# A two-layer hybrid decoder trunk on eight cores: seven block products for 27 of the 32 output projections, down weights cast from DRAM to DRAM, and the first powers ahead of later casts

## The chip, the cores and the metric

The kernel runs on the 8 cores of one Trainium2 chip. Every core computes 4 of the 32 sequences, all cores run the same program, and they exchange nothing. The time is the device time of the slowest core, in microseconds (us), a median over runs. A core has TensorE (PE, matmuls; PEld is its weight load), VectorE (DVE), ScalarE (ACT), GpSimd (POOL) and SyncE (SP), which here only issues DMAs. SP and POOL each have a DMA queue; the DMAs of both run on the same 16 DMA engines. A DMA that changes the type (f32 to bf16, a "cast") is issued by POOL.

## What is computed

Two layers over 2048 tokens of width 1024, with a mixer and a feed-forward network (FFN) in each:

```
for i in (0, 1):
    hn = rms_norm(h, mix_norm[i])
    if i == 0:   # mixer A
        z = hn @ a_w_in + a_b_in                 # 1792 columns
        attn = sliding_window_attention(...)     # 8 heads, window 128
        conv = conformer_conv(...)               # GLU, causal depthwise 31, LN, silu
        h = h + concatenate([attn, conv]) @ a_w_out
    else:        # mixer C
        z = hn @ c_w_in                          # 1536 columns
        pool = multiscale_pool(...); sgu = chunked_spatial_gating(...)
        h = h + concatenate([pool, sgu]) @ c_w_out
    hn = rms_norm(h, ffn_norm[i])
    h = h + (silu(hn @ w_gate[i]) * (hn @ w_up[i])) @ w_down[i]   # D_FF = 2816
out = rms_norm(h, final_norm)
```

Both output projections are products of a 512-token tile (512 x 1024, bf16) with a 1024 x 1024 weight.

## The kernel before

**Tiles and phases.** A core takes its 8192 tokens in 16 tiles of 512 (four blocks `b` of 128). That makes 32 mixers (`mixer[0]` to `mixer[31]`: A of tile 0, A of tile 1, C of tile 0, A of tile 2, ...) and 32 FFNs (`ffn[0]` ...: layer 0 of tile 0, layer 0 of tile 1, layer 1 of tile 0, ...). Mixer 0 runs alone. Then **phase** n runs FFN n with mixer n+1 woven into it, so that PE always has matmuls of one while the other waits for DVE, ACT or POOL.

**What sets the order.** Each engine's program is written by `walk`, which reads a table of tokens (ORDER_0 for mixer 0; ORDER_A and ORDER_C for a phase with an A or a C mixer; ORDER_A0 for phases 0 and 2, in which the FFN weights of a layer are used for the first time; ORDER_C0 and ORDER_C1 for phases 1 and 3; ORDER_F and ORDER_T at the end) and emits, for its engine, the tokens it knows. So the table is the order of every engine's queue, and semaphores tie the engines.

**Tokens.** FFN: `g.f`, `u.f` are gate and up products of the 22 slices of D_FF (8 matmuls each on PE); `th.f` (ACT, silu part) and `st.f`, `tt.f` (DVE) read them from PSUM; `d.i` are the eight down products of 22 matmuls (`rs.i` adds them to h). From phase 3 on the down product is already made of seven block products, `s.0` to `s.13` of 11 matmuls each. `wg.j` (DVE, `gain_F`) multiplies a freshly cast gate/up slab by the norm's gain, `kF.j` (SP, `keep`) stores it to DRAM for the later tiles. `LF.k` and `LM.k` load the next weight slab into a ring: ringF has five slots of 1 MB for the FFN, ringM three for the mixer. A slot is free when PE has finished with its slab and its store has landed (`free_F`, `free_M`). Mixer A: `q k v ga gg` input projection, `S` scores, `sm mx ex ey pn` softmax (DVE and ACT), `tp xt tr xs` transposes, `P xo` values, `c xc la pq l2 l3 xl` convolution and LayerNorm. Mixer C: `z vv uu`, `pl pw sg`. Each mixer ends with the output projection `o.0` to `o.7` (`proj_out`: half of the columns, block b, 8 matmuls of 128 x 512 over the 8 slices of the concatenated input: catA holds the first four, catB the last four), `ro.i` (DVE, `resid`: h += product), `so.i` (ACT, squares), `s2 p2` (mean square, power -1/2 on POOL), `nf` (ACT, scaled row), `tf gf` (transposed into hnTF). The next FFN begins when `gf.3` is done.

**The start.** `fc.0` to `fc.3` (`first_cast`) cast the first weight slabs, `fx.1` loads the next tile of x, `sa sx pa ns tn gn` is the first norm with its powers `pa` on POOL, `wm` the gain on the mixer's weights, `q.0` the first product.

**Down weights.** In phases 0 and 2 each of the six down slabs of a layer is cast from the input `wsrc` into a ringF slot, used from there, and stored to `dscr`; phases 1 and 3 read `dscr` to form the sums of weights (`tscr`).

Of the kernel before, what the change touches and what calls it, by code (L numbers as in the profile page):

```python
# [18 lines left out]
NB = 4  # L19
EPS = 1e-5  # L20
SLAB = 4096
RF = 5
RM = 3
JT = 5
NPH = 4
# [38 lines left out]
ta.6 sq.2 ta.7 s.10 sq.3 gf.2 s.11 rs.10 s.12 rs.11 LF.17 LF.18 gf.3 s.13 rs.12 rs.13 LF.19 LF.20
# [3 lines left out]
q.0 sr.0 gz ca.0 ca.1 ca.2 sr.1 sv.0 pf.0 q.1 sr.2 sv.1 pf.1 sr.3 sv.2 pf.2 q.2 xq.0 sv.3 pf.3 xq.1 q.3 xq.2 k xq.3  # L68
LM.0 v xk ga.0 xv LM.1 gg.0 xa.0 S.0 xg.0 wg.0 g.0 sm.0 gl.0 ga.1 th.0 mx.0 gg.1 xa.1 st.0 ex.0 S.1 LM.2 u.0 ey.0 xg.1
ga.2 pn.0 kF.0 g.1 tt.0 gl.1 gg.2 th.1 xa.2 st.1 wg.1 u.1 xg.2 gl.2 g.2 LF.0 tt.1 ga.3 th.2 st.2 gg.3 xa.3 u.2 xg.3  # L70
LM.3 sm.1 gl.3 tp.0 kF.1 g.3 xt.0 tt.2 sh.0 mx.1 wg.2 u.3 th.3 st.3 ex.1 tr.0 tt.3 LF.1 S.2 g.4 fi.0 xs.0 ey.1 sm.2
sto.0 sh.1 u.4 th.4 mx.2 P.0 kF.2 lx.0 g.5 xo.0 st.4 ex.2 tt.4 pn.1 S.3 th.5 c.0 ey.2 sh.2 st.5 sm.3 wg.3 u.5 LM.4
pn.2 g.6 LF.2 tt.5 sh.3 tp.1 th.6 S.4 mx.3 xt.1 u.6 st.6 ex.3 g.7 kF.3 tt.6 sm.4 ey.3 tr.1 wg.4 u.7 mx.4 xs.1 th.7 g.8
pn.3 LF.3 ex.4 ey.4 S.5 st.7 P.1 tt.7 u.8 th.8 sm.5 xo.1 g.9 st.8 kF.4 tt.8 mx.5 wg.5 u.9 th.9 st.9 ex.5 tp.2 LF.4 S.6
tt.9 g.10 pn.4 xt.2 ey.5 u.10 sm.6 th.10 g.11 mx.6 kF.5 tr.2 st.10 th.11 wg.6 u.11 tt.10 xs.2 ex.6 st.11 S.7 xc.0 LF.5
g.12 ey.6 tt.11 fi.1 P.2 th.12 u.12 fi.2 sto.1 xo.2 lx.1 st.12 sto.2 c.1 lx.2 kF.6 tt.12 fi.3 tp.3 xc.1 LM.5 g.13
sto.3 xt.3 lx.3 pn.5 wg.7 u.13 th.13 sm.7 tr.3 LF.6 c.2 st.13 xs.3 tt.13 mx.7 g.14 LM.6 xc.2 ex.7 P.3 u.14 th.14 xo.3
st.14 ey.7 g.15 tt.14 kF.7 c.3 th.15 st.15 tp.4 xc.3 LM.7 LM.8 wg.8 u.15 xt.4 pn.6 g.16 LF.7 tt.15 la.0 tr.4 th.16
u.16 xs.4 la.1 pq.0 g.17 st.16 kF.8 pq.1 tt.16 l2.0 wg.9 u.17 th.17 l2.1 la.2 P.4 LF.8 st.17 g.18 pq.2 xo.4 tt.17 l2.2
# [1960 lines left out]
```

## Time and profile before

| | us |
|---|---|
| median of 3 runs (5297.44 to 5329.75) | 5301.31 |
| the profiled execution, slowest core | 5300.16 |
| its span, core 0 | 5298.6 |
| spans of the eight cores | 5265.6 to 5298.6 |
| PE busy (96% of the span) | 5065.4 |
| DVE busy (53%) | 2815.5 |
| ACT busy (36%) | 1894.3 |
| POOL busy (15%) | 775.5 |

The page's section 2 cuts the span into 40 slices of 132 us. PE stands at 4, 7, 7 tenths in the first three, at 8 in slice 6 (`4779989999...`), and at 9 in all the others. Section 4 follows the chain that ended last: PE is 85% of it, DMA 7%, DVE 3%. The mean granted TensorE clock of the cores is 0.983 to 0.985.

### The profile page before, as it was taken

How to read it: one execution, taken by the hardware profiler on the slowest of the kernel's cores; microseconds unless marked ns; L12 is line 12 of the kernel's file. 1: busy time of each engine (PE TensorE's matmuls, PEld its weight loads, DVE VectorE, ACT ScalarE, POOL GpSimd, SP SyncE). 2: the span in 40 equal slices, each digit the busy share in tenths (PEclk: the TensorE clock that was granted, in tenths of full speed). 3: DMA queues.
4: the chain of work that ended last, by engine and by line, in shares of the span. 5: the costliest groups of instructions: out<-in, count | busy, mean ns of one | idle time of the engine just before them, and what ended most of it. 6: DMA issues, size and time to landing. Idle time of an engine off the chain costs nothing.

```text
span 5298.6 us, 84188 instructions; the slowest of 8 cores (5265.6 to 5298.6 us)
## 1 busy us (share of the span) xinstructions
PE 5065.4 (96%) x26734; PEld 2386.3 (45%) x26946; DVE 2815.5 (53%) x5230; ACT 1894.3 (36%) x4073; POOL 775.5 (15%) x1100
## 2 busy tenths in 40 slices
PE   4779989999999999999999999999999999999999
PEld 2334434444444444444444444444444444444444
DVE  5545445654656455465645546455554645545444
ACT  2422323333333433333343333334333433333231
POOL 1101100111111111111111111111111111111101
PEclk8889999999999999999999999999999999999999
DMA  8698897776777777777777766777777677777655
GB/s 197 154 201 235 202 222 248 222 246 214 228 221 224 234 216 236 224 214 224 236 226 222 239 224 201 230 231 232 226 235 229 194 235 224 239 219 232 208 160 207
DMA packets 547809, 1167.52 MB, mean 220 GB/s; under 512 B 362673, under 2 KB 368689, under 8 KB 449842
## 3 DMA queue, kind: packets, MB, share of 16 engines
q1 hardware_dynamic: 507554, 1076.63, 65.3%
q0 software_dynamic: 39824, 85.48, 8.2%
q8 instruction: 229, 3.75, 0.3%
q14 instruction: 202, 1.65, 0.1%
HBM read 1019.89 MB, written 95.42 MB: 210 GB/s over the span
## 4 chain that ended last, share of the span: by engine, by line
PE 85%; DMA 7%; DVE 3%; SPq 2%; issue 2%; ACT 1%; POOL 0%; DVEq 0%; ACTq 0%; POOLq 0%
PE psum L589 84%; DMA ringF<-tscr 2%; DMA hnTM<-arena 1%; DMA ringF<-wsrc 1%; SPq L1967 1%; DVE ringF L1237 1%; DMA tscr<-ringF 1%; ACT arena L1003 1%; ACT hnr L1003 0%; DVE small L1434 0%; SPq L1854 0%; DVE ringF L1233 0%; PE psum L864 0%; DMA wscr<-ringF 0%; DMA G<-arena 0%
## 5 line engine op out<-in xcount | busy, mean ns | idle before, releaser
L589 PE MATMUL psum<-hnTF,ringF 128*128 128x512 bf16 x11264 | 2526.9, 381 | 56.4 <-DVE ringF L1237 43.5
L589 PEld LDWEIGHTS psum<-hnTF,ringF 128*128 128x128 bf16 x11264 | 1082.3, 98 | 1355.3 <-issue 124.6
L1003 ACT ACTIVATE th<-psum 128x512 f32<-128x512 f32 x762 | 453.2, 595 | 1576.8 <-PE psum L589 1559.9
L589 PE MATMUL psum<-ringF,actb 128*128 128x512 bf16 x4240 | 953.8, 380 | 35.0 <-DMA ringF<-wsrc 19.0
L1241 DVE SCALAR_TENSOR_TENSOR th<-th,psum 128x512 f32<-128x512 f32 x704 | 483.3, 687 | 584.6 <-ACT th L1003 581.7
L589 PEld LDWEIGHTS psum<-ringF,actb 128*128 128x128 bf16 x4356 | 423.4, 98 | 541.2 <-issue 46.4
L1003 ACT ACTIVATE junk<-h 128x512 bf16<-128x512 f32 x512 | 321.1, 627 | 799.1 <-POOL h L1704 315.6
L1233 DVE TENSOR_TENSOR actb<-psum,th 128x512 bf16<-128x512 f32 x704 | 486.0, 690 | 199.2 <-PE psum L589 177.3
L589 PE MATMUL psum<-hnTM,ringM 128*128 128x512 bf16 x2144 | 487.4, 383 | 12.1 <-DVE ringM L1237 10.9
L1704 POOL TENSOR_TENSOR h<-h,th 128x512 f32<-128x512 f32 x232 | 294.7, 1286 | 1028.7 <-ACT th L1003 787.5
L1241 DVE SCALAR_TENSOR_TENSOR h<-psum,h 128x512 f32<-128x512 f32 x314 | 211.7, 690 | 433.1 <-PE psum L589 400.2
L589 PEld LDWEIGHTS psum<-hnTM,ringM 128*128 128x128 bf16 x2144 | 210.4, 99 | 266.8 <-issue 22.4
L1233 DVE TENSOR_TENSOR h<-psum,h 128x512 f32<-128x512 f32 x256 | 176.4, 691 | 248.5 <-PE psum L589 248.2
L1658 POOL TENSOR_TENSOR stat<-stat,col_mh 128x1 f32<-128x1 f32 x320 | 173.0, 552 | 902.6 <-DVE stat L1241 802.6
L589 PE MATMUL psum<-ringM,hnTM 128*128 128x512 bf16 (+1 forms) x1504 | 255.0, 326 | 10.3 <-DMA hnTM<-arena 4.4
L589 PE MATMUL psum<-ringM,catB 128*128 128x512 bf16 x1011 | 262.6, 380 | 0.7
L589 PE MATMUL psum<-ringM,catA 128*128 128x512 bf16 x988 | 258.3, 380 | 3.0 <-ACT catA L1003 1.1
L1733 POOL DMA_DIRECT2D G<-arena x256 | 140.3, 560 | 464.9 <-DVE arena L1241 464.7
L589 PEld LDWEIGHTS psum<-ringM,hnTM 128*128 128x128 bf16 x1536 | 129.8, 98 | 135.7 <-issue 14.6
L1003 ACT ACTIVATE hnr<-h,stat 128x1024 bf16<-128x1024 f32 x128 | 146.4, 1147 | 93.4 <-DMA hnTF<-hnr 77.6
L1241 DVE SCALAR_TENSOR_TENSOR th<-psum,th 128x512 f32<-128x512 f32 x116 | 80.3, 692 | 178.4 <-PE psum L589 176.7
L1003 ACT ACTIVATE arena<-h,stat 128x1024 bf16<-128x1024 f32 x128 | 142.6, 1140 | 72.9 <-DMA hnTM<-arena 56.8
(121 smaller groups left out, 3807.1 us busy)
## 6 DMA issues: line engine op xcount, KB each, us to landing
ringF<-wscr SPq DMA_DIRECT2D x330, 1024.0 KB, 6.9
ringM<-wscr SPq DMA_DIRECT2D x210, 1024.0 KB, 6.0
ringF<-dscr SPq DMA_DIRECT2D x91, 1024.0 KB, 6.5
ringF<-tscr SPq DMA_DIRECT2D x87, 1024.0 KB, 5.8
out<-h SPq DMA_DIRECT2D x64, 512.0 KB, 5.5
ringF<-wsrc POOLq DMA_DIRECT2D x31, 1024.0 KB, 20.0
h<-x POOLq DMA_DIRECT2D x60, 512.0 KB, 6.2
wscr<-ringF SPq DMA_DIRECT2D x27, 1024.0 KB, 11.5
```

The source lines that it names most:

```text
L589: return e.matmul(o, lhsT=lhsT, rhs=rhs, start=start, stop=stop)
L1003: return e.activation(out=o, in_=in_, func=func, **kw)
L1233: return e.tensor_tensor(out=o, in0=a, in1=b, op=op)
L1237: return e.tensor_scalar(out=o, in0=a, scalar1=s1, scalar2=None, op0=op0)
L1241: return e.scalar_tensor_tensor(out=o, in0=a, scalar=s, in1=b, op0=op0, op1=op1)
L1658: return e.tensor_tensor(out=o, in0=o, in1=col_mh[:], op=ALU.pow)
L1704: e.tensor_tensor(out=hs, in0=hs, in1=th[p][:], op=ALU.add).then_inc(sem["po_ta"], 1)
L1733: e.dma_start(out=G[q * 32:q * 32 + 32, i * 4:i * 4 + 4, 8:136], in_=gluS[i * 32:i * 32 + 32, :, q, :]).then_inc(sem["shG"][i], 16)
L1967: e.dma_start_transpose(out=hnT_F[:, b, :, :], in_=hnrow[b % 2][:]).then_inc(sem["turn_f"][b], 16)
```

## The change

Three parts go in together.

1. **Output projections of mixers 5 to 31 (JW = 5) by seven block products.** With the 512 tokens cut in two (blocks 0, 1 and blocks 2, 3), the inner size in two (catA, catB) and the columns in two, the product is made of seven products of sums (the tokens `y.0` to `y.13`, 4 matmuls each, one per block p of the half) in place of eight. New on DVE: `y1` to `y4`, sums of the inputs, and `ry.2` to `ry.13`. New on ACT: `yc.0`, `yc.1`, which copy the first product to `ysum`. New on POOL: `yt.0` to `yt.7`, which add `ysum` into h. The sums of weights are formed once (`wo`, `ko` in the phases with mixers 3 and 4), kept in `oscr`, and loaded as 2.5 slabs in place of one. `osum` and `ysum` lie in the arena where the convolution has its buffers, so ORDER_A has the convolution and its LayerNorm earlier (`c.1` after u.8 where it was after g.15), and `y` begins after u.20 where `o` began after s.4. In ORDER_C `y` begins after u.8, where `o` did, with gate and up products between.
2. **Down weights.** `cd.0` to `cd.5` (POOL) cast a layer's six down slabs from `wsrc` straight into `dscr`: for layer 0 after the last `f0` cast of mixer 0, for layer 1 in phase 1. Phases 0 and 2 then load them like any other slab. ORDER_A0 is written anew: `wg.j` stands two or more slices ahead of the product that reads the slab, `kF.j` right behind it, and `o` follows `d.7` where it stood between d.5 and d.6.
3. **First powers.** POOL's wait for the constants moves from ahead of `fc.0` to ahead of the first power; `fc.2`, `fc.3` and `fx.1` follow the powers; `fc.1` waits for x.

The core of the diff:

```diff
-fc.0 fc.1 fc.2 fc.3 fx.1 sa.0 gz ca.0 ca.1 ca.2 sa.1 sx.0 pa.0 sa.2 sx.1 pa.1 sa.3 sx.2 pa.2 ns.0 sx.3 pa.3 ns.1 tn.0
+fc.0 fc.1 sa.0 gz ca.0 ca.1 ca.2 sa.1 sx.0 pa.0 sa.2 sx.1 pa.1 sa.3 sx.2 pa.2 ns.0 sx.3 pa.3 fc.2 fc.3 fx.1 ns.1 tn.0
...
+    prep_o = {3: 0, 4: 1}
+    oB = [8 * min(j, JW) + 14 * max(0, j - JW) for j in range(len(mixer) + 1)]
...
+                def product_out(i):
...
+                    o, p = divmod(i, 2)
...
+                    elif i in (4, 5):
+                        e.wait_ge(sem["ac_yc"], 2 * m + i - 3)
+                    elif i >= 6:
+                        e.wait_ge(sem["dv_ro"], rB[j] + i - 5)
...
+                    for k in range(4):
+                        if o in (0, 3):
+                            lhs = catA[:, p, k, :]
+                        elif o in (1, 5):
+                            lhs = catB4[:, p, k, :]
+                        elif o == 2:
+                            lhs = osum[:, p, k, :]
+                        elif o == 4:
+                            lhs = catA[:, p + 2, k, :]
+                        else:
+                            lhs = catB4[:, p + 2, k, :]
+                        ins = mm(bank(4 + i % 4), lhs, w[:, o % 2 * 4 + k, :], k == 0, k == 3)
...
+                def first_product(p):
+                    e.wait_ge(sem["pe_o"], oB[j] + p + 1)
...
+                    act(ysum[p], bank(4 + p), AF.Copy).then_inc(sem["ac_yc"], 1)
...
+                    if o == 1:
+                        e.wait_ge(sem["po_yt"], 8 * m + p + 1)
+                        ins = tt(h11, pb, h11, ALU.add)
+                    elif o == 2:
+                        tt(h12, pb, h12, ALU.add)
+                        ins = tt(h22, pb, h22, ALU.add)
...
+                    hs = h[t % 3][:, b, half * 512:half * 512 + 512]
+                    e.tensor_tensor(out=hs, in0=hs, in1=ysum[p], op=ALU.add).then_inc(sem["po_yt"], 1)
...
+            def cast_down(l, j):
+
+                key = ("dn%d" % l, j)
+                o, i = cast_in(key, down_part(l, j // 3, j % 3 * 8, slab_width(key) // 512))
+                e.dma_start(out=o, in_=i).then_inc(sem["caD%d" % l], 16)
...
-            e.wait_ge(sem["dv_c0"], 1)
```

How the change moves instructions is shown at three places. A row is line, operation, output<-input, shape and how many in a row; x with three numbers is a DMA's shape.

**POOL, the start of the program, before.** ringM and ringF are weight slots, wsrc the f32 weights, h<-x the second tile, stat the powers.

```order
L1655 UNCONDITIONAL_BRANCH [waits barrier_Pool_Activation_PE_DVE_SP_gather]
L1781 DMA ringM<-wsrc 128x4x1024 [waits dv_c0]
L1781 DMA ringM<-wsrc 128x2x1024
L1781 DMA ringM<-wsrc 128x4x1024 [waits caM0]
L1781 DMA ringF<-wsrc 128x4x1024 [waits caM1]
L1661 DMA h<-x 128x1024 x4
L1658 TENSOR_TENSOR stat<-stat,col_mh 128x1 [waits dv_sx] x4
```

The same place after the change:

```order
L1804 UNCONDITIONAL_BRANCH [waits barrier_Pool_Activation_PE_DVE_SP_gather]
L1951 DMA ringM<-wsrc 128x4x1024
L1951 DMA ringM<-wsrc 128x2x1024 [waits in_x]
L1807 TENSOR_TENSOR stat<-stat,col_mh 128x1 [waits dv_c0,dv_sx]
L1807 TENSOR_TENSOR stat<-stat,col_mh 128x1 [waits dv_sx] x3
L1951 DMA ringM<-wsrc 128x4x1024 [waits caM0]
L1951 DMA ringF<-wsrc 128x4x1024 [waits caM1]
L1810 DMA h<-x 128x1024 x4
```

The four powers moved ahead of two casts, of their waits for earlier casts, and of four loads of x; the first cast waits for nothing.

**PE, the output projection of a C mixer, before.** hnTF,ringF are gate and up products, ringM,catA and ringM,catB the halves of one projection product.

```order
L589 MATMUL psum<-catA,wpool_b 128x512
L589 MATMUL psum<-wst_b,arena 128x128 x4
L589 MATMUL psum<-hnTF,ringF 128x512 x32
L589 MATMUL psum<-ringM,catA 128x512 x4
L589 MATMUL psum<-ringM,catB 128x512 x4
```

The last two rows come eight times in all, 64 matmuls with nothing between. After, in mixer 6 (ringM,arena is the product of `osum`):

```order
L610 MATMUL psum<-hnTF,ringF 128x512 x32
L610 MATMUL psum<-ringM,catA 128x512 x8
L610 MATMUL psum<-ringM,catB 128x512 x8
L610 MATMUL psum<-hnTF,ringF 128x512 x8
L610 MATMUL psum<-ringM,arena 128x512 x8
L610 MATMUL psum<-ringM,catA 128x512 x4
L610 MATMUL psum<-hnTF,ringF 128x512 x8
L610 MATMUL psum<-ringM,catA 128x512 x4
L610 MATMUL psum<-hnTF,ringF 128x512 x8
L610 MATMUL psum<-ringM,catA 128x512 x8
L610 MATMUL psum<-ringM,catB 128x512 x8
L610 MATMUL psum<-hnTF,ringF 128x512 x8
```

One more row of eight catB matmuls follows: 56 matmuls, with groups of eight gate or up matmuls between them.

**PE, the end of phase 0, before.** ringF,actb is a down product `d`, identb,hnr the transposes `tf` of the next FFN's input, `h 128x128` a constant.

```order
L589 MATMUL psum<-ringM,catA 128x512 x4
L589 MATMUL psum<-ringM,catB 128x512 x4
L589 MATMUL psum<-ringF,actb 128x512 x22
L969 MATMUL psum<-identb,hnr 128x128 x16
L589 MATMUL psum<-ringF,actb 128x512 x22
L969 MATMUL psum<-identb,hnr 128x128 x16
L589 MATMUL psum<-h 128x128 x8
```

After the change, first from the last but one down product on to the first product of the projection:

```order
L610 MATMUL psum<-ringF,actb 128x512 x22
L610 MATMUL psum<-arena,vtok 64x256 x4
L610 MATMUL psum<-ringF,actb 128x512 x22
L825 MATMUL psum<-identb,hnr 128x128 x8
L610 MATMUL psum<-hnr,vtok 64x256 x4
L610 MATMUL psum<-ringM,catA 128x512 x4
L610 MATMUL psum<-ringM,catB 128x512 x4
```

Then from the eighth and last product of the projection on (the six between look like it):

```order
L610 MATMUL psum<-ringM,catA 128x512 x4
L610 MATMUL psum<-ringM,catB 128x512 x4
L1030 MATMUL psum<-identb,hnr 128x128 x32
L610 MATMUL psum<-h 128x128 x8
L610 MATMUL psum<-hnTF,ringF 128x512 x32
```

The last two down products stood between the projection and the transposes; they now stand ahead of the projection, with the last head pair's transposes (`tp.7`, `tr.7`) and values (`P.7`) between, and the transposes follow the projection directly.

## Rows read from the trace of the kernel before

**Rows 1.** Stretches of core 0: us, busy by engine (PE, PEld, DVE, ACT, POOL), PEclk, DMA share, GB/s.

```profile
200.00:400.00 200.00, 161.94 (x915) 75.68 (x919) 105.75 (x248) 59.04 (x150) 21.77 (x34) 0.92 0.87 206
...
600.00:800.00 200.00, 166.80 (x940) 79.56 (x944) 106.79 (x251) 61.54 (x156) 21.41 (x33) 0.94 0.90 223
...
1000.00:5200.00 4200.00, 4176.12 (x21920) 1957.32 (x22096) 2267.89 (x4107) 1550.81 (x3331) 637.19 (x885) 1.00 0.73 223
```

**Rows 2.** Waits of PE over the span: total us, times, longest.

```profile
PE psum L589 <- DVE ringF L1237: 47.9, 20, 4.6
...
PE psum L589 <- DMA ringF<-wsrc: 19.0, 4, 8.8
```

**Rows 3.** Timeline, output projection of a C mixer: start, us, instruction, idle before.

```profile
2134.27 1.03 PE L589 MATMUL psum<-ringM,catA 128*128 128x512 bf16 x4
...
2135.13 1.03 PE L589 MATMUL psum<-ringM,catB 128*128 128x512 bf16 x4
...
2136.26 0.69 DVE L1233 TENSOR_TENSOR h<-psum,h 128x512 f32<-128x512 f32 x1 [1.03 <-PE psum L589]
```

**Rows 4.** Groups by line and shape: busy us, mean ns, idle before.

```profile
L1233 DVE TENSOR_TENSOR h<-psum,h 128x512 f32<-128x512 f32 x256 | 176.4, 691 | 248.5 <-PE psum L589 248.2 <-issue 0.3
...
L1233 DVE TENSOR_TENSOR asum<-actb 128x1024 bf16<-128x1024 bf16 x58 | 40.2, 693 | 8.6 <-DVE actb L1233 5.5
...
L1704 POOL TENSOR_TENSOR h<-h,th 128x512 f32<-128x512 f32 x232 | 294.7, 1286 | 1028.7 <-ACT th L1003 787.5 <-DVE th L1241 241.1
```

**Rows 5.** Timeline: a POOL add that begins beside a DVE add of SBUF operands.

```profile
2032.07 1.70 DVE L1233 TENSOR_TENSOR actb<-asum,actb 128x1536 bf16<-128x1536 bf16 x2 [1.97 <-PE psum L589]
...
2033.28 1.61 POOL L1704 TENSOR_TENSOR h<-h,th 128x512 f32<-128x512 f32 x1 [1.98 <-ACT th L1003]
```

**Rows 6.** The attention part of an A phase, columns as in rows 1.

```profile
2258.00:2306.00 48.00, 48.00 (x273) 21.16 (x272) 42.60 (x88) 22.84 (x76) 8.74 (x16) 1.00 0.74 199
```

**Rows 7.** DVE groups of the A mixer: scores, their maximum, the convolution's read.

```profile
L1233 DVE TENSOR_TENSOR arena<-psum,mask 128x1024 f32<-128x1024 f32 x64 | 78.0, 1218 | 41.3 <-PE psum L589 41.0
L1434 DVE TENSOR_REDUCE small<-arena 128x4 f32<-128x1024 f32 x64 | 77.8, 1215 | 3.4
...
L1233 DVE TENSOR_TENSOR arena<-psum,convb 128x512 f32<-128x512 f32 x64 | 44.1, 689 | 50.1 <-PE psum L589 49.7 <-issue 0.4
```

**Rows 8.** Timeline of the start: the first casts, the norm, its powers, the first product.

```profile
14.39 1.63 POOL L1781 DMA_DIRECT2D ringM<-wsrc  x2 [13.69 <-DVE mask L1563]
...
19.53 0.15 DVE L1237 TENSOR_SCALAR stat<-stat 128x1 f32<-128x1 f32 x1 [0.88 <-ACT arena L1003]
...
30.73 2.12 POOL L1658 TENSOR_TENSOR stat<-stat,col_mh 128x1 f32<-128x1 f32 x4
...
44.74 11.45 PE L589 MATMUL psum<-hnTM,ringM 128*128 128x512 bf16 x40 [7.58 <-DVE ringM L1237]
```

**Rows 9.** Stretch ahead of phase 0, columns as in rows 1.

```profile
150.00:200.00 50.00, 34.88 (x192) 17.61 (x195) 12.67 (x28) 24.74 (x43) 5.09 (x11) 0.74 0.18 48
```

**Rows 10.** POOL's DMA queue from 100 to 150 us: packets, MB, share of 16 engines.

```profile
q0 software_dynamic: 2270, 4.49, 59.3%
```

**Rows 11.** Timeline of phase 0: a gain on DVE, the product behind it, a down product.

```profile
316.90 2.18 DVE L1237 TENSOR_SCALAR ringF<-ringF,cols_s 128x512 bf16<-128x512 bf16 x8
...
319.34 3.16 PE L589 MATMUL psum<-hnTF,ringF 128*128 128x512 bf16 x8 [3.41 <-DVE ringF L1237]
...
382.00 2.72 PE L589 MATMUL psum<-ringF,actb 128*128 128x512 bf16 x6 [8.76 <-DMA ringF<-wsrc]
```

**Rows 12.** Waits of POOL from 0 to 1000 us: total us, times, longest.

```profile
POOL ringF L1668 <- DMA wscr<-ringF: 201.6, 18, 36.5
```

**Rows 13.** Timeline of mixer 0's end: last values, last projection product, `gf.3`.

```profile
160.48 1.49 PE L589 MATMUL psum<-ringM,catA 128*128 128x512 bf16 x3 [1.11 <-ACT catA L1003]
...
174.35 1.03 PE L589 MATMUL psum<-ringM,catB 128*128 128x512 bf16 x4
...
180.26 0.69 DVE L1541 COPY hnTF<-psum 128x1024 bf16<-128x1024 bf16 x1 [0.48 <-PE psum L969]
```

More of the change, by code:

```diff
@@ L231, in slab_width @@
         return 8 * 256
+    if nm[:2] == "oy" and j == 3:
+        return SLAB // 2
     if nm == "cv":
@@ L391, in pieces, with slabs_mixer @@
         return {"pp": 4, "sd": 2 if key[1] in (2, 6, 8) else 1}.get(key[0][:2], 1)
+    prep_o = {3: 0, 4: 1}
+    oB = [8 * min(j, JW) + 14 * max(0, j - JW) for j in range(len(mixer) + 1)]
+    rB = [8 * min(j, JW) + 12 * max(0, j - JW) for j in range(len(mixer) + 1)]
+    def slabs_mixer(j):
+        kind = mixer[j][0]
+        keys = SLABS_A if kind == "A" else SLABS_C
+        return keys if j < JW else keys[:-1] + [("oy%d" % (kind == "C"), i) for i in (1, 2, 3)]
     seqM, base = [], [0]
@@ L396, in build @@
             base.append(len(seqM))
-            seqM += [(key, kind == "C" and t == 0) for key in (SLABS_A if kind == "A" else SLABS_C)]
+            seqM += [(key, kind == "C" and t == 0) for key in slabs_mixer(j)]
     storesF, storesM = [], []
@@ L474, in build @@
         sa_junk = [view(arena, (4 + i * 2) * KB, 1024, BF) for i in range(2)]
+        ysum = [view(arena, 8 * KB + i * 2 * KB, 512, F32) for i in range(2)]
+        osum = view(arena, 12 * KB, 1024, BF).rearrange("p (b k t) -> p b k t", b=2, t=128)
+        catB4 = catB[:].rearrange("p k (b t) -> p b k t", t=128)
         gl_th = view(arena, 12 * KB, 512, F32)
@@ new lines, in out_sum_1, with out_sum_3 @@
+                def out_sum_1(_):
+                    if kind == "A":
+                        e.wait_ge(sem["ac_xo"], 8 * t + 8)
+                        e.wait_ge(sem["ac_xl"], 2 * t + 2)
+                    else:
+                        e.wait_ge(sem["ac_xw"], 4 * t + 4)
+                        e.wait_ge(sem["dv_cb"], 4 * t + 4)
+                    tt(osum, catA[:, 2:4, :, :], catB4[:, 2:4, :, :], ALU.add).then_inc(sem["dv_yx"], 1)
+                def out_sum_3(_):
+                    e.wait_ge(sem["dv_yx"], 4 * m + 1)
+                    a = catA[:, 2:4, :, :]
+                    tt(a, catA[:, 0:2, :, :], a, ALU.subtract).then_inc(sem["dv_yx"], 1)
@@ L1721, in rsqrt_x @@
                 def rsqrt_x(b):
+                    if t == 0 and b == 0:
+                        e.wait_ge(sem["dv_c0"], 1)
                     e.wait_ge(sem["dv_sx"], 4 * t + b + 1)
```

337 lines of the change are left out of this document (224 added, 113 removed).

## The prediction

> **What bounds the kernel now.** I read the stretches first, then the waits of PE, then the timeline where PE waits. From 1000 to 5200 us PE is busy 4176 of 4200 us at full clock (2.4 GHz), DVE 54%, ACT 37%, POOL 15%; so there only fewer PE instructions can bring time, if their places are not taken by waits. In phases 0 and 2 it is otherwise: PE lacks 38 and 33 of 200 us [rows 1]. PE's waits are few: 47.9 us for the gain on a fresh slab and 19.0 us for a cast into ringF, nearly all there [rows 2].
>
> **Seven products.** One product of four matmuls starts 0.86 us after the one before, so a matmul of 512 columns takes 0.216 us [rows 3]. 27 mixers lose 8 of their 64 each: 216 x 0.216 = **-46.7 us**.
>
> The Trainium skill (TensorE: Matmul & The Clock Gate, Part 1) tells of a current limiter that holds a die at 13/16 of the clock once three cores run dense matmuls. All eight are dense here and the rows stay at 0.216 us with a granted clock of 1.00. By that rule it would be about 0.265 us and -57 us, an estimate from the page; the trace disagrees.
>
> DVE takes six more reads of PSUM per mixer at 0.69 us and four sums of 1024 bf16 at 0.69 us, 6.9 us; POOL eight adds at 1.29 us, 10.3 us [rows 4], where phases last some 155 us and DVE stands at 54%, POOL at 15% [rows 1]: no engine becomes full by that. What counts is the relay: product, copy on ACT, add on POOL, add on DVE, next product in the same bank. Follow a C mixer from y.0 at 0. PE: y.0 to y.3 until 3.46, a gate product of eight matmuls (1.73) until 5.18, y.4, y.5 until 6.91, then y.6, which needs `ry.2`. DVE starts 0.27 us after a product's end (0.86 after 2135.13 to 2136.26) [rows 3]; I take 0.15 between other engines. Copy of y.0: 1.13 to 1.82 (as long as a DVE add). `yt.0`: 1.97 to 3.26. `ry.2`: 3.4 to 4.1. Slack 2.8 us. y.8 needs `ry.4` at about 8.1 and starts at 12.1; y.12 needs `ry.8` at 14.5 and starts at 17.3. In an A mixer s.0, s.1 (2.4 us) stand where the C mixer has gate and up products, so its slack is no smaller. So nothing waits by this count. For handoffs that I set too short I take 0.15 us per mixer, **+4 us**; the bound above is one more product's time each, 27 x 0.86 = 23 us, that below is 0. If this cover went, a relay that is late by all of its parts once (0.69 + 1.29 + 0.69) would cost 2.7 us a mixer.
>
> A POOL add that starts beside a DVE add of two SBUF operands took 1.61 us in place of 1.29 [rows 5]. The skill (SBUF — State Buffer) says that such a pair shares a port by an exclusive lock, the second waiting for the whole of the first. By that, `yt.0`, `yt.1` and the sum `y2` in turn put `ry.2` at 5.9 us, still before 6.9; it raises the chance of the first rival, not the sum.
>
> The A phase is tighter: the convolution and LayerNorm move into slices 8 to 12. In the attention stretch DVE is busy 42.6 of 48 us with PE never idle [rows 6]. Between `tt.7` and `tt.12` stand ten gate and up reads (0.69), four convolution reads (0.69), two scores (1.22), two maxima (1.22) [rows 7], and softmax and LayerNorm parts that I put at 12 us by the same spacing: 27 us of DVE, beside PE's ten products of 1.73 plus three of convolution (about 2.0) and attention: 25.4 us. The backlog is some 2 us; a read may be late by 5.2 us (u, g, u) before PE stands. No cost; the bound is a rival.
>
> Weight traffic grows by 1.5 MB per mixer, 40 MB in 1168, on DMA engines at 73% [rows 1]: nothing.
>
> **The start.** The first cast is issued at 14.4, the powers' inputs are ready at 19.5, but POOL does the powers at 30.7, behind waits for casts; PE's first product starts at 44.7 [rows 8]. After, the powers follow their inputs, 30.7 - 19.5 = 11 us earlier, less what the first cast, now in flight beside x, costs x (at most its own 6 us). All behind is a chain of ACT, DVE and PE steps that moves along. I take **-10 us** (-5 to -12).
>
> **Down weights and gains.** Ahead of phase 0, from 150 to 200 us, the DMA engines are 18% busy [rows 9]: 41 us are free. A cast takes 0.593 x 50 / 4.49 = 6.6 us of all engines per MB [rows 10]; the six slabs of 5.5 MB take 36 us. They fit, and leave the ring of phase 0. There a gain of 2.18 us on DVE ends just as PE waits 3.4 us for it, and a down product waits 8.8 us for its cast [rows 11]. DVE is not waiting for data; the gain stands too late in its order, and new ones stand two slices ahead. For that the cast must come earlier: POOL waited 201.6 us for stores [rows 12], and stores now follow the gain at once. Waits of this kind add up, in phases 0 and 2, to 42 us for gains (16 times) and 19 for casts, 61. I take nine tenths, **-55 us**; the bounds are 0 and -61, nearer the full since DVE, not DMA, holds the gain.
>
> **What comes back.** In phases 0 and 2 d.6 and d.7 no longer cover the end. Mixer 0 shows the bare end: from the last product's end (174.35 + 0.86 = 175.2) to `gf.3` done (180.26 + 0.69 = 180.95) 5.7 us, of which the transposes fill 1.7: 4.0 us idle. Ahead of o.0, the last head pair's chain leaves three gaps like the 1.11 us there, 3 us [rows 13]. In phase 2 `wo` puts four bf16 sums of 2048 elements on DVE between the `gf`; by 0.69 us for 1024 each takes 1.4 at most, and the chain gets some 4 us longer. Together 7 + 7 + 4 - 1.5 (a wait that phase 2 has already): **+16.5 us** (8 to 25). `wo` in phase 3 lies between down products: +1.
>
> **Sum.** -46.7 + 4 - 10 - 55 + 16.5 + 1 = -90. The profiled execution took 5300.2, which stands 1 us under the median shown: **5210 us**.
>
> **The rivals.**
> *The relay stalls.* Every mixer loses about what it saves (1.7 us), by port locks and a POOL that does the `ta` adds as well. For: rows 5, three engines in a ring. Against: 2.8 us of slack. 5210 - 4 + 46 = 5252. Chance 0.12.
> *Casts from DRAM to DRAM are slow or block POOL.* Eleven casts would be in flight where at most five were; if POOL must wait for room, the convolution's powers right behind `cd.5` wait too, one cast's 20 us or more in mixer 0, and spilled traffic takes some 20 us in phases 0 to 2. For: no row shows such a cast. Against: 41 us free. 5250. Chance 0.12.
> *The casts change does nothing.* Fresh slabs land too late for the earlier gains, the waits only change their name, and the tails are paid: 5210 + 55 = 5265. For: DMA engines 87 and 90% busy in phases 0 and 2 [rows 1]. Against: 36 us of it leave phase 0. Chance 0.07.
> *Slower.* DVE in slices 8 to 12 of the 13 A phases that have the new order. Each would have to lose 90 / 13 = 7 us for no gain, and 11 us for 1% more (5355); the tally above would have to be wrong by some 10 us in 27. Chance 0.03.
>
> **How the numbers follow.** The forecast has 0.63 (own range 5190 to 5235), the rest 0.03 is small mixtures. The range to 5262 takes in the first two rivals and leaves out the third and fourth, what is under 5190, and the tails of the others, under 2 in 10. A measurement of this kernel can tell about 1% (53 us) from no change; faster by over 1% is under 5248: all of the forecast, half of the first two rivals, some of the rest: 0.79. Within 1%: 0.17. Slower: 0.04.
>
> **What would show it.** PE with 216 matmuls less, and over 99% busy from 1000 us on; no wait on POOL or DVE at ringM,catA, ringM,catB or ringM,arena above 0.5 us. The first power before 24 us, the first product before 38. DMA share from 140 to 190 us near 1. The waits on ringF gains under 8 us in all and none on wsrc; new idle time of 4 us ahead of g.0 of phase 1 and 8 of phase 3. Wrong it is if PE waits about a microsecond in every mixer, if POOL stands behind `cd`, or if the A phase shows waits for DVE.

## The result, and the profile after

| | before | after |
|---|---|---|
| median of 21 runs each, all counted | 5329.75 us | 5289.64 us |
| fastest run | 5297.44 | 5272.51 |
| ratio of the comparable runs | | 0.9954, 95% interval 0.9939 to 0.9968 |
| spans of the eight cores in the profiled execution | 5265.6 to 5298.6 | 5239.5 to 5283.4 |

The change makes the kernel about 24 us faster (17 to 32 by the interval); 90 were forecast. In some executions the granted clock of one die or both is lower for a stretch (0.81, the 13/16 that the prediction set aside, from 2000 us on in the profiled execution of the first run with layer 1's casts left out, core 7), so ratios compare only the others (called comparable here), and stages are read from cores without it.

The busy times of the page, core 6 of after:

```profile
PE 5037.8 (95%) x26730; PEld 2373.8 (45%) x26730; DVE 3065.5 (58%) x5508; ACT 1923.5 (36%) x4127; POOL 1084.9 (21%) x1316
```

The stretches of after, columns as in rows 1:

```profile
150.00:200.00 50.00, 38.15 (x228) 19.62 (x228) 16.64 (x41) 24.30 (x42) 5.09 (x11) 0.83 0.99 145
200.00:400.00 200.00, 170.87 (x968) 82.68 (x966) 107.33 (x249) 67.20 (x165) 22.18 (x36) 0.92 0.79 196
400.00:600.00 200.00, 143.64 (x661) 64.79 (x661) 76.34 (x144) 39.26 (x67) 16.60 (x26) 0.86 0.93 211
600.00:800.00 200.00, 184.07 (x1083) 91.59 (x1082) 110.42 (x264) 70.77 (x167) 24.35 (x42) 0.97 0.85 207
```

The third of them in the kernel before (core 0), which [rows 1] leave out:

```profile
400.00:600.00 200.00, 187.99 (x956) 90.03 (x964) 92.55 (x183) 62.57 (x113) 25.89 (x43) 0.96 0.82 219
```

From 200 to 400 and from 600 to 800 PE is busier than in [rows 1], as forecast. From 400 to 600, which was no part of the forecast, PE is busy 144 us; before it was 188. Equal windows don't hold equal work, so the stages are needed. A phase has 22 first reads of a gate product on DVE (th<-th,psum); the first of them marks the phase's start. The table has the medians over the eight cores of one execution each, in us, worked out from those instructions' start times. The further columns are kernels of the experiments: P1 part 1 alone, out layer 1's casts left out, St the start alone (on the kernel before), and the change with the casts moved (Mv), moved later (La), with two of layer 0's late too (L0), split (Sp) and paced (Pa). The kernels ran on several chips, on which the kernel before took 5304 to 5324 us; the ratios further down compare each with the kernel before on its own chip, the whole spans here don't. Of the columns, out, Sp and Pa are of one chip, and P1, St, La and L0 of another:

```
                 before   after    P1     out     St      Mv      La      L0      Sp      Pa
to phase 0        210.4   204.8   209.6   205.7   203.0   205.8   205.5   206.0   205.5   204.5
phase 0           216.4   201.7   214.7   201.4   215.9   219.4   199.9   198.2   196.9   200.8
phase 1           185.6   237.7   184.4   186.1   184.3   189.0   202.8   200.7   195.9   234.6
phase 2           202.0   186.1   207.4   184.9   199.7   187.5   184.7   185.9   185.3   185.8
phase 3           177.8   182.5   181.9   182.6   177.4   182.8   183.7   179.0   183.5   182.5
phases 4 to 30   4180.4  4133.8  4134.1  4134.9  4178.9  4143.6  4134.7  4135.8  4133.6  4134.4
whole span       5290.5  5267.3  5252.9  5212.1  5279.5  5248.9  5226.1  5222.0  5218.8  5260.6
```

So the change saves 47 us in phases 4 to 30, 31 in phases 0 and 2, 6 at the start, and loses 52 in phase 1 and 5 in phase 3. (Medians of parts don't add up exactly: the whole spans differ by 23.)

The waits of PE over the span of after:

```profile
PE psum L610 <- DVE th L1315: 32.6, 4, 13.0
...
PE psum L610 <- DMA ringF<-dscr: 15.9, 7, 7.0
...
PE psum L610 <- DMA ringM<-wscr: 14.2, 3, 9.6
PE psum L610 <- DMA ringF<-wscr: 12.0, 2, 11.3
PE psum L610 <- DMA G<-arena: 8.9, 2, 8.2
...
PE psum L610 <- DVE ringF L1311: 4.5, 1, 4.5
```

Against [rows 2] the waits for gains on ringF fell from 47.9 to 4.5 us, and the one that is left is mixer 0's; none is for a cast. In their place stand waits for loads, and for `th`. Where they are is shown by the timeline of phase 1 (start, us, instruction, idle before it):

```profile
458.67 3.00 POOL L1823 DMA_DIRECT2D dscr<-wsrc  x4
...
460.53 3.10 SPq L2000 DMA_DIRECT2D ringF<-dscr  x4
...
487.68 3.08 DVE L1307 TENSOR_TENSOR ringF<-ringF 128x1024 bf16<-128x1024 bf16 x4 [15.59 <-DMA ringF<-dscr]
...
491.50 5.29 PE L610 MATMUL psum<-hnTF,ringF 128*128 128x512 bf16 x16 [13.05 <-DVE th L1315]
...
508.14 5.50 PE L610 MATMUL psum<-hnTF,ringF 128*128 128x512 bf16 x16 [11.35 <-DMA ringF<-wscr]
...
520.42 3.08 DVE L1307 TENSOR_TENSOR ringF<-ringF 128x1024 bf16<-128x1024 bf16 x4 [26.88 <-DMA ringF<-dscr]
...
524.25 5.98 PE L610 MATMUL psum<-hnTF,ringF 128*128 128x512 bf16 x16 [10.60 <-DVE th L1315]
```

POOL issues four of layer 1's six casts (`cd`) within 3 us at 458.7. The table has them between slices 12 and 16, but they wait for nothing, and POOL, which has little in its queue, had run ahead to them. Of SP's next four pieces of the down weights (ringF<-dscr), issued from 460.5 to 463.6, the last landed at 487.6, 24 us after its issue. DVE forms the sums of weights from them, in order, ahead of the `st` and `tt` that free PE's banks; so DVE stands 15.6 and 26.9 us, and PE 13.1 and 10.6, with 11.4 for a gate and up slab between (issued at 467.0, landed at 507.9). After each wait the clock is low: 16 matmuls take 5.3 to 6.0 us where by the 0.216 us of [rows 3] they take 3.5. From 480 to 520 the granted clock is 0.69, so for a good part the lower of the two levels, 1.2 GHz; PE had stood for 13 and 11 us there.

```profile
440.00:480.00 40.00, 35.06 (x195) 16.87 (x193) 21.78 (x44) 10.78 (x18) 7.25 (x10) 1.00 1.02 203
480.00:520.00 40.00, 10.80 (x32) 3.85 (x32) 5.34 (x8) 1.19 (x2) 0.00 (x0) 0.69 1.01 186
```

### The profile page after: what moved, and what is told of

Same layout as the page of the kernel before. It is cut to its first block, busy times and chain, and to the rows that moved or that the text cites. A ratio compares the mean times of both kernels' runs of the same rounds, so it can differ in the third digit from the quotient of the medians.

```text
span 5283.4 us, 85916 instructions; the slowest of 8 cores (5239.5 to 5283.4 us)
## 1 busy us (share of the span) xinstructions
PE 5037.8 (95%) x26730; PEld 2373.8 (45%) x26730; DVE 3065.5 (58%) x5508; ACT 1923.5 (36%) x4127; POOL 1084.9 (21%) x1316
## 4 chain that ended last, share of the span: by engine, by line
PE 81%; DMA 10%; DVE 2%; issue 2%; SPq 2%; ACT 1%; POOL 1%; DVEq 0%; ACTq 0%; POOLq 0%
PE psum L610 80%; DMA ringF<-tscr 2%; DMA hnTM<-arena 1%; DMA G<-arena 1%; DMA tscr<-ringF 1%; SPq L2139 1%; DMA ringM<-wscr 1%; DMA ringF<-dscr 1%; POOL h L1922 1%; DMA ringF<-wsrc 1%; ACT hnr L1064 0%; ACT arena L1064 0%; SPq L2019 0%; DVE ringF L1307 0%; ACT junk L1064 0%
## 5 line engine op out<-in xcount | busy, mean ns | idle before, releaser
L610 PE MATMUL psum<-ringF,actb 128*128 128x512 bf16 x4356 | 965.6, 380 | 24.0 <-DMA ringF<-dscr 15.9
L1859 POOL TENSOR_TENSOR h<-h,th 128x512 f32<-128x512 f32 x232 | 305.4, 1332 | 811.9 <-ACT th L1064 527.4
L1922 POOL TENSOR_TENSOR h<-h,arena 128x512 f32<-128x512 f32 x216 | 302.0, 1418 | 603.2 <-ACT arena L1064 450.5
L1307 DVE TENSOR_TENSOR h<-psum,h 128x512 f32<-128x512 f32 x310 | 202.8, 683 | 63.2 <-PE psum L610 60.5
L610 PE MATMUL psum<-ringM,catA 128*128 128x512 bf16 x808 | 202.0, 384 | 2.2 <-ACT catA L1064 2.2
L1064 ACT ACTIVATE arena<-psum 128x512 f32<-128x512 f32 (+2 forms) x174 | 102.2, 596 | 265.5 <-PE psum L610 119.0
L610 PE MATMUL psum<-ringM,catB 128*128 128x512 bf16 x808 | 197.0, 383 | 0.0
```

The source lines that it names most:

```text
L610: return e.matmul(o, lhsT=lhsT, rhs=rhs, start=start, stop=stop)
L1064: return e.activation(out=o, in_=in_, func=func, **kw)
L1307: return e.tensor_tensor(out=o, in0=a, in1=b, op=op)
L1859: e.tensor_tensor(out=hs, in0=hs, in1=th[p][:], op=ALU.add).then_inc(sem["po_ta"], 1)
L1922: e.tensor_tensor(out=hs, in0=hs, in1=ysum[p], op=ALU.add).then_inc(sem["po_yt"], 1)
```

## The experiments

The first theory was that the burst is the fault: four casts at once. Its rivals were that phase 1 has no room for 36 us of DMA work wherever it stands, and that the new order of phase 1 is to blame and not the casts.

**Layer 1's casts paced at their places in the table.**

```diff
-                    steps["cd"] = lambda k: cast_down(1, k)
+                    def paced(k):
+                        e.wait_ge(sem["pe_u"], 22 + 13 + k)
+                        cast_down(1, k)
+                    steps["cd"] = paced
```

> The changed kernel, but each cast of a down slab of layer 1 (cd.0 to cd.5 in phase 1) waits on POOL until PE has finished the up product beside which the table has it (u.12 to u.17), so that the six leave one after the other. Theory 1, the burst: in the changed kernel POOL issued four of them within 3 us at 458.7, because nothing ahead of them in its queue waits, and 4 MB of casts held up the loads of the weight sums, on which DVE and then PE waited (35 us of PE before slice 14). Then the waits on th and on the ringF load in phase 1 go back under 5 us in all, but the same 5.5 MB now meets the loads of the down slabs, so PE waits there rise above the 14 us of the changed kernel: phase 1 takes 205 to 225 us in place of 244, the time 5255 to 5270. Theory 2, the traffic itself is too much wherever in phase 1 it stands: no more than 10 us come back, over 5273. Theory 3, the DMA engines of a DRAM to DRAM cast are not to blame but the new order of phase 1: no change, 5283.

That run gave one comparable time, 5297.2 us (the kernel before took 5311.6 to 5330.7 beside it), and no ratio. The same kernel again:

> The first run of this study again, with each of layer 1's casts held on POOL until PE is at its place in the table (u.12 to u.17 of phase 1). Since casts moved out of phase 1 took it to 189 us, the question is what pacing alone gives. Theory 1 (the burst is the whole cost): phase 1 under 205 us, ratio under 0.990. Theory 2 (phase 1 has no room for 36 us of DMA work, however spread): phase 1 at 215 us or more, ratio over 0.992.

Ratio 0.9916 (0.9891 to 0.9942), whose interval just touches that of the change. The casts did spread (core 1; the first two and the last are shown):

```profile
480.22 0.78 POOL L1823 DMA_DIRECT2D dscr<-wsrc  x1 [28.12 <-PE psum L610]
490.47 0.74 POOL L1823 DMA_DIRECT2D dscr<-wsrc  x1 [9.47 <-PE psum L610]
...
527.87 0.74 POOL L1823 DMA_DIRECT2D dscr<-wsrc  x1 [2.77 <-PE psum L610]
```

but PE's waits in phase 1 only moved to the slices behind them:

```profile
PE psum L610 <- DVE th L1315: 20.2, 3, 15.3
PE psum L610 <- DMA ringF<-wscr: 17.1, 1, 17.1
```

Phase 1 takes 234.6 us, 3 less than with the burst, and no other stage is shorter by more than 1. The burst theory falls: spread over 50 us in the middle of phase 1 the casts cost 49 us in place of 52.

**Layer 1's casts left out** (the phases of layer 1 read layer 0's down weights, and wait for layer 0's casts, so that all loads stay; the kernel leaves out layer 1's own down weights, and its output is another):

```diff
-                    steps["cd"] = lambda k: cast_down(1, k)
+                    pass
...
-            return dscr[l, half, :, f * 512:(f + n_f) * 512]
+            return dscr[0, half, :, f * 512:(f + n_f) * 512]
```

> The changed kernel with layer 1's six down casts left out; the phases of layer 1 read layer 0's down weights from DRAM instead, so all loads stay and only the casts' traffic is gone. The bound of what the casts of layer 1 cost. Theory 1 and 2 (casts): phase 1 back to about 187 us, 5283 - 57 = 5226 and a ratio of about 0.986 or lower. Theory 3 (the order or the loads): phase 1 stays over 230 us, 5283.

> Layer 1's down casts left out again, its phases reading layer 0's down weights from DRAM: the bound of what placing these casts can give. From the runs since: phase 1 at 185 us, all else as the changed kernel, 5265 - 52 = 5213 us by the median span and a ratio of 0.986; under 0.986 if the casts also slow other phases.

Ratios 0.9863 (0.9833 to 0.9892) and 0.9821 (0.9779 to 0.9863). Phase 1 is back at 186.1, half a microsecond above the kernel before, all other stages within 1.2 us of the change. So the 52 us are these casts' traffic; the order of phase 1 costs nothing.

**Moved to the second half of phase 0.** From 340 to 400 us the DMA engines of after are 42% busy:

```profile
340.00:400.00 60.00, 52.66 (x284) 25.32 (x282) 16.91 (x40) 25.01 (x55) 5.75 (x9) 0.94 0.42 113
```

```diff
+                if n == 0:
+                    def paced(k):
+                        e.wait_ge(*((sem["pe_u"], 21 + k) if k < 2 else (sem["pe_d"], 2 * k - 2)))
+                        cast_down(1, k)
+                    steps["cd"] = paced
```

> The changed kernel with layer 1's six down casts moved to the second half of phase 0, cd.0 and cd.1 after the last two up products, cd.2 to cd.5 beside the down products (each waits for PE at its place). From 340 to 400 us of the changed kernel the DMA engines are 28 to 49% busy, 35 us free, and six casts at 6.6 us per MB are 36. Theory 1 (burst in a full phase): phase 1 falls from 244 to about 187 us as before the change, the ratio goes to 0.985, near 5225; at most 10 us of it is lost to casts still in flight at 400 us. Theory 2 (any DRAM to DRAM cast of 5.5 MB costs its 36 us somewhere): phase 0 or 1 is longer by 30 us, 5255 to 5260. Theory 3 (order of phase 1): no change, 5283.

Ratio 0.9891 (0.9858 to 0.9924). Phase 1 takes 189.0 us, but phase 0 takes 219.4: the first casts met the loads of layer 0's own down slabs (core 3, phase 0):

```profile
PE psum L610 <- DMA ringF<-dscr: 15.3, 2, 8.7
```

Its phases 4 to 30 are 10 us longer than as changed, though the edit doesn't touch them; why stays open.

**The same, later**: `pe_d` at 4, 6, 7, 8, then `pe_o` at 12 and 16.

> As the run that moved layer 1's casts into phase 0, but later: cd.0 after d.3, cd.1 after d.5, cd.2 after d.6, cd.3 after d.7, cd.4 after o.3 and cd.5 after o.7, so that the loads of phase 0's own down slabs (15 us of waits when the casts met them, phase 0 at 220 us) have nearly all landed. Theory 1 (a burst costs what it meets): phase 0 falls from 220 to 203 to 208 us, phase 1 stays at 187 to 195, the time 5240 to 5252. Theory 2 (36 us of DMA work must be paid somewhere in phases 0 and 1): the sum of phases 0 and 1 stays at 408 to 414 us, no change to 5263.

Ratio 0.9896 (0.9880 to 0.9912). Phase 0 is back at 199.9, phase 1 at 202.8; the two together are 402.7 in place of 408.4 (and 439.4 as changed). Neither theory of this run has it all: the last three casts land between 408 and 425 us, and around the start of phase 1 PE waits 15.7 us (core 0) for gains on fresh ringM slabs where the changed kernel has 7.2.

**Two of layer 0's casts late as well** (after `v` and `gg.0` of mixer 1):

> The run above with two of layer 0's six down casts (cd.4, cd.5) also taken out of mixer 0 and issued after the v product and after gg.0 of mixer 1, at about 212 and 220 us. In the changed kernel the six, issued within 5 us at 121.8, were in flight until about 220, and PE waited 9.6 us at 217.6 for a ringM slab whose load took 24 us in place of 6. Theory 1 (the first burst holds up that load): the wait falls under 5 us and phase 0 is 3 to 8 us shorter than in the run above. Theory 2 (the stores of fresh gate and up slabs hold it up, or the casts only meet the next loads): phase 0 within 3 us of the run above.

Ratio 0.9876 (0.9861 to 0.9892), phase 0 at 198.2, 1.7 us less. PE's wait for a ringM load (7.8 us on core 5 as changed) is gone, but one for the shuffled G behind it is longer, 13.5 in place of 1.5 (core 5):

```profile
PE psum L610 <- DMA G<-arena: 13.5, 1, 13.5
```

So the two casts only met the next loads, as the second theory of this run has it; that the first half of phase 0 has no room anywhere is not shown, since only these two places were tried.

**Split**: as the run above, but layer 1's casts stand three in phase 0 after d.3, d.5 and d.6, and three in phase 1 after u.20, d.1 and d.3.

> The run with two of layer 0's casts late, and layer 1's six casts split: cd.0 to cd.2 in phase 0 after d.3, d.5 and d.6, cd.3 to cd.5 in phase 1 after u.20, d.1 and d.3. In the run above the last three met the loads and casts of phase 1's first 60 us (DMA engines at 100%, 12 us of PE waits for gains on fresh ringM slabs in place of 7), and from 540 to 600 us the engines were 66% busy, 20 us free. Theory 1 (a cast costs what it meets): phase 1 falls from 201 us to 190, phase 2 stays at 186, ratio 0.985 to 0.9865, near 5230. Theory 2 (it only moves the collision, to phase 1's own down slabs or to the casts for phase 2): no change, 0.9876.

> The split version again for its ratio, since only one undisturbed execution of it was had (5225.3 us beside 5317 us and more for the kernel before). By the stages (phase 0 at 197, phase 1 at 196, 5219 us median span in place of 5267) it should be 0.9 percent under the changed kernel: a ratio of 0.985 to 0.988 over the kernel before, 5225 to 5240 us. If the placing only helps by chance of one execution, the ratio is over 0.990.

The first gave one comparable time, 5225.3 us, the second a ratio of 0.9868 (0.9820 to 0.9915). In the first, phases 0 and 1 take 196.9 and 195.9 us, and the median span is 5218.8, 7 us above the kernel without these casts on the same chip; in the second, on cores 4 to 7, they take 199.8 and 198.5. The four versions with casts in phase 0 (moved, later, two late, split) beat both kernels: their ratios' intervals end at 0.9924 or below. The last three of them the ratios can't tell apart; that the split is the best rests on the stages: phases 0 and 1 together take 408.4, 402.7, 398.9 and 392.8 us in the four, and 387.5 without layer 1's casts. Columns as in rows 1, core 3 of the first:

```profile
340.00:400.00 60.00, 52.66 (x278) 25.59 (x276) 15.49 (x34) 24.07 (x51) 8.58 (x12) 0.92 0.81 161
400.00:460.00 60.00, 52.84 (x275) 25.44 (x275) 31.74 (x73) 17.18 (x26) 9.97 (x15) 0.93 0.87 227
460.00:540.00 80.00, 78.80 (x387) 36.46 (x386) 44.17 (x71) 22.06 (x41) 2.97 (x5) 1.00 0.97 278
```

PE is busy 78.8 of 80 us from 460 to 540; in after the same stretch has 45.0.

**Eight products again**, with all else as changed (`JW = 32`, `prep_o = {}`, the orders of A and C phases of the kernel before):

> The changed kernel with the projections of mixers 5 to 31 as eight products again, in the orders of the kernel before for these phases, and without the sums of weights; casts, start and the orders of phases 0, 1 and 3 stay as changed (the late loads of ringM too). Theory 1 (block products gave their full saving and the loss is elsewhere): 48.6 us slower than the changed kernel, about 5330, a ratio of 1.005 over the kernel before. Theory 2 (the relay or the contention of new traffic gives part of the saving back): less than 35 us slower, under 5318.

No ratio: two comparable times, 5328.0 both, beside 5311.6 to 5330.7 of the kernel before. On cores 0 to 3 phases 4 to 30 take 4182.3 us by the median, where the same cores had 4133.4 as changed and 4180.9 before: 48.9 us come with the seven products.

**Part 1 alone**, casts, stores and start as before:

> Part 1 of the change alone: seven block products for mixers 5 to 31, with the down weights, the casts, the start and the orders of mixer 0 and of phases 0 and 1 as in the kernel before (only the sums of weights and two loads of ringM are new at the end of phase 0 and 2). Theory 1 (the block products save all they should, the first thousand us lose it through layer 1's casts): phases 4 to 30 take some 4140 us in place of 4186, phase 1 stays at 187, and the ratio is 0.991, near 5255: part 1 alone beats the whole change. Theory 2 (new traffic or DVE and POOL work of the block products is what slows the first phases too): phase 1 takes over 200 us and the ratio is 0.995 or more.

Ratio 0.9938 (0.9920 to 0.9956); by the median spans it is 14 us better than the whole change (5252.9), though on another chip and with overlapping intervals of the ratios, so that it beats the change is likely and not shown. Phase 1 is at 184.4. It also prices the sums of weights: phase 2 is 5.4 us longer than before and phase 3 4.1.

**The start alone:**

> Part 3 of the change alone on the kernel before: the wait for the constants moved to the first power, fc.2, fc.3 and fx.1 behind the powers, fc.1 waits for x. The first product starts at 38.5 us in place of 44.7, as in the changed kernel. Theory 1: these 6 us stay to the end, a ratio of 0.9988, near 5296. Theory 2: phase 0's waits for casts take them back, ratio 1.000.

Ratio 1.0010 (0.9987 to 1.0033), which can't tell 6 us (a ratio of 0.9988) from nothing. The stages show phase 0 beginning 7.4 us earlier and none of it lost in phase 0; whether it reaches the end stays open.

## Why the prediction was wrong

**The step that failed** is the one on down weights and gains. It fitted "the six slabs of 5.5 MB" into the 41 us ahead of phase 0, and that was all it counted. But there are two sets of six, and the second stands in phase 1; the step put it at nothing, without a place or a price. And the price itself, 6.6 us of all engines per MB, was taken from casts into SBUF ([rows 10]). The row for 400 to 600 us of the kernel before, shown above, had the answer: DMA engines 82% busy, so 36 us free in 200, no more than the work by the forecast's own 6.6 us a MB, in a phase where DVE and PE live on loads that come just in time. The order of instructions had it too: on POOL the first four casts follow `zprev` directly (458.67 us behind 457.84). Measured: +52 us.

What the price was is shown where POOL's queue moves nothing but such casts and no data of the other queue is in flight (core 0; packets, MB, share of 16 engines, which adds up packet times and can pass 100%): first the kernel before from 142 to 150 us, with casts into ringF, then after from 155 to 163 us, with `cd`:

```profile
q0 software_dynamic: 676, 1.34, 106.4%
...
q0 software_dynamic: 426, 0.85, 103.5%
```

That is 6.4 and 9.7 us of all engines per MB; in these 8 us the eight cores move 1.34 to 1.43 MB before and 0.69 to 0.95 after. At 9.7 us six slabs are 53 us of work and not 36: more than the 41 us free ahead of phase 0, more than the 36 free in phase 1, and more than the 35 in the second half of phase 0, where the moved casts were put. There layer 1's casts still cost 21 and 15 us of phases 0 and 1 (408.4 and 402.7 against 387.5), and split over two stretches 5. That this price, and not the traffic's place alone, makes the loss was not tried by a run of its own.

The others, forecast and measured, in us by the stages:

```
seven products, phases 4 to 30   -46.7 + 4        -46.6
phases 0 and 2                   -55 + 16.5       -14.7 - 15.9 = -30.6
start                            -10               -5.6
wo in phase 3                     +1               +4.7
casts of layer 1                   0              +52.1
sum                              -90              -26
```

- **Seven products**: right in the count and in the price, 1.73 us a mixer. The 4 us for short handoffs weren't needed. Over the whole span the groups of the projection show 2.2 us of waits at catA, for ACT, and none at catB and at arena; from 1000 to 5200 us PE is busy 4183.8 of 4200 us (4176.1 before), and all its waits there but 0.2 us are for DMAs:

```profile
L610 PE MATMUL psum<-ringM,catA 128*128 128x512 bf16 x808 | 202.0, 384 | 2.2 <-ACT catA L1064 2.2
...
L610 PE MATMUL psum<-ringM,arena 128*128 128x512 bf16 x216 | 51.0, 379 | 0.0
```

- **The relay rival** fell, by the slack. What speaks for it in [rows 5], a POOL add and a DVE add that slow each other, is real, and larger than there:

```profile
L1922 POOL TENSOR_TENSOR h<-h,arena 128x512 f32<-128x512 f32 x216 | 302.0, 1418 | 603.2 <-ACT arena L1064 450.5 <-DVE arena L1307 152.7
...
L1307 DVE TENSOR_TENSOR catA<-arena,catA 128x1024 bf16<-128x1024 bf16 x27 | 47.1, 1745 | 13.4 <-PE psum L610 13.4
...
L1307 DVE TENSOR_TENSOR catB<-catB,catA 128x1024 bf16<-128x1024 bf16 x27 | 31.2, 1155 | 0.0
...
L1307 DVE TENSOR_TENSOR arena<-catA,catB 128x1024 bf16<-128x1024 bf16 x27 | 18.7, 692 | 3.0
```

  The sums `y2` and `y4` stand beside POOL's first adds and take 1.75 and 1.16 us by the mean; the same shape without them takes 0.69 (`y1`). So the four sums take 4.3 us a mixer, where the prediction has 2.8. POOL's adds take 1.42 us in place of 1.29. The Trainium skill (SBUF — State Buffer, Who interferes with whom) has a DVE instruction with two SBUF inputs and a POOL instruction that reads SBUF lock a shared port against each other, and the trace agrees: `y2` took 1.05 us more and `y4` 0.46. The slack ahead of `ry.2`, 2.8 us by the prediction's count, covered it: the product behind it (ringM,arena) never waits.

- **DVE in slices 8 to 12 of the A phases**: no loss. They are among phases 4 to 30, and from 1000 to 5200 us no wait of PE is for DVE.

- **Gains**: right in the waits that would go, wrong in what would be left. The waits it named went from 47.9 and 19.0 to 4.5 and 0. POOL's waits for stores went from the 201.6 us of [rows 12] to 6.1, though not for nothing: in the same stretch its waits for PE to free a ringF slot rose, so both together fell from 321 to 201 us:

```profile
POOL ringF L1668 <- PE psum L589: 119.6, 13, 17.0
...
POOL ringF L1817 <- PE psum L610: 195.3, 18, 46.3
```

  The first is the kernel before, the second after. PE got new waits too, so the third rival (the waits only change their name) held in part: in phases 0 and 2 of the kernel before (core 0) 62 us of the named waits stood, after (core 6) none, but there are 9.6 us for a ringM load, 11.4 for arena from DVE (3.0 before) and 8.2 for G (5.2 before). The queue behind the gains was DMA, and was forecast as DVE alone. The six casts of layer 0, issued from 121.8 on, were forecast at 36 us of the engines and are 53 by the price above; beside other casts and loads the engines were 99% busy from 150 to 200 us, and the last cast landed at 229. The ringM load that PE waits for at 217.6 had taken 24 us:

```profile
121.78 4.41 POOL L1823 DMA_DIRECT2D dscr<-wsrc  x6
...
217.61 3.57 PE L610 MATMUL psum<-hnTM,ringM 128*128 128x512 bf16 x8 [9.63 <-DMA ringM<-wscr]
...
273.09 3.77 PE L610 MATMUL psum<-ringM,G 128*128 128x128 bf16 x36 [7.53 <-DVE arena L1307]
```

- **The start**: the first cast, at 1.58 us, flies beside x; the first power is at 22.57, as forecast, but its inputs come later: the last of the four at 25.38, where [rows 8] have 19.53. So x, with the cast beside it, came 5.9 us later, the whole of what was set as the bound; the first product is 6.3 us earlier, and not 10:

```profile
1.58 0.91 POOL L1951 DMA_DIRECT2D ringM<-wsrc  x1 [0.88 <-POOLq L333]
...
22.57 0.56 POOL L1807 TENSOR_TENSOR stat<-stat,col_mh 128x1 f32<-128x1 f32 x1 [5.51 <-DVE stat L1311]
...
38.49 6.72 PE L610 MATMUL psum<-hnTM,ringM 128*128 128x512 bf16 x17 [7.58 <-DVE ringM L1311]
```

- **What comes back**: ahead of g.0 of phase 3 PE waits 5.04 us for `gf.3`, with `wo` between the `gf` on DVE, and 2.5 us in the transposes ahead of it, near the 8 of the forecast; at the end of phase 0 the transposes wait 2.7 us, where 4 were forecast. 5.4 us for `wo` in phase 2 (part 1 alone) was forecast as 4. In phase 3 it cost 4 us, not 1; what it delays there was not tried.

**The second rival**, casts slow or in the way, named the resource and the price ("no row shows such a cast"), with a chance of 0.12 and "some 20 us in phases 0 to 2". One half of its mechanism, a POOL that is held up, is not what happened: POOL issued four casts in 3 us. It was the loads of the other queue that waited. Without layer 1's casts the ratios are 0.9863 and 0.9821, which is 5227 and 5205 us beside 5300, and the median span is 78 us shorter; so the rest of the sum gave most of the 90 us forecast, with phases 0 and 2 some 8 us, the start 4 and `wo` 4 short of their terms, and the unneeded 4 us for handoffs on the other side.

## What to carry to other kernels

Give every transfer that a change adds a place and a window of its own, per layer or per phase, price it from a row of its own kind (source, target, cast), and hold its work against the share that the DMA engines have left there; a mean over 200 us is too coarse where loads come just in time. A token's place in a table is no time: an instruction that waits for nothing is issued as soon as its engine comes to it. Here, spreading the transfer over a full stretch gained 3 of 52 us; split over two stretches with idle DMA engines, it gained nearly all by the spans.

## What was not expected of the hardware

- A load of 256 KB pieces, 5.7 us to landing (median, phase 1, casts left out), took up to 24.6 us from the start of its issue beside the casts in after, and a neighbour of 1 MB 40.9 us, though SP's queue is not POOL's.
- A DMA from DRAM to DRAM with the cast took 9.7 us of all engines per MB (core 0, 155 to 163 us) where a cast into SBUF took 6.4 (142 to 150 us of the kernel before), both alone; from 465 to 500 us, mixed with loads, it moved 2.71 MB at 68.1% of 35 us, 8.8 us per MB. So it was the kind of the DMA, and not a full stretch, that the price forecast missed, by about half.
